# A seventh gather buffer, and tile 0's expert sum placed ahead of tile 1's first pairs

**Trace summary.** One profiled execution on the slowest core, in us unless ns is written; L12 is line 12 of the kernel. 1 busy time (PEld: TensorE's weight loads), 2 busy tenths in 40 slices (PEclk: granted clock), 3 DMA queues, 4 the chain that ended last, 5 costly groups with the idle time before them and its releaser, 6 DMA issues. The chain is left out here.

```text
span 1565.2 us, 17793 instructions
## 1 busy us (share of the span) xinstructions
PE 1251.6 (80%) x6212; PEld 871.7 (56%) x6212; DVE 898.7 (57%) x1790; ACT 481.5 (31%) x1177; POOL 284.4 (18%) x295
## 2 busy tenths in 40 slices
PE   6998899998778847756856656877689997988996
PEld 3887576653323317655733523654359994746772
DVE  1866367577799856679969876544432534511001
ACT  2103432333323325334434732211132233611112
POOL 0121013344434432223212231221100000000000
PEclk6999899999999988978878877999989999999998
DMA  9991049999999998999998999999958665366883
GB/s 349 374 340 64 28 159 426 427 426 427 426 427 427 427 397 338 426 404 372 398 422 369 371 362 386 405 425 425 410 210 302 214 213 217 108 210 247 294 310 122
DMA packets 71987, 512.00 MB, mean 327 GB/s; under 512 B 8144, under 2 KB 8288, under 8 KB 10976
## 3 DMA queue, kind: packets, MB, share of 16 engines
q0 software_dynamic: 40400, 290.46, 45.3%
q1 hardware_dynamic: 30496, 216.78, 36.7%
q10 hardware_dynamic: 1008, 3.67, 0.7%
HBM read 509.83 MB, written 1.05 MB: 326 GB/s over the span
## 5 line engine op out<-in xcount | busy, mean ns | idle before, releaser
L1004 PE MATMUL bank<-arena,diag 128*128 128x512 f32 x512 | 240.9, 620 | 51.1 <-ACT diag L1485 51.1
L1029 PEld LDWEIGHTS bank<-act_t,ring 128*128 128x128 f32 x2048 | 245.4, 200 | 45.5 <-issue 38.5
L1029 PE MATMUL bank<-act_t,ring 128*128 128x128 f32 x2048 | 249.4, 283 | 26.0 <-DMA ring<-in_weights 20.3
L2010 DVE SCALAR_TENSOR_TENSOR junk<-arena,bank 128x1024 f32<-128x1024 f32 x128 | 155.7, 1216 | 122.3 <-DMA arena<-in_experts,arena 122.0
L640 POOL DMA_INDIRECT arena<-in_experts,arena x128 | 129.9, 1015 | 431.2 <-DVE junk L2021 398.4
L1004 PEld LDWEIGHTS bank<-arena,diag 128*128 128x128 f32 x512 | 97.2, 197 | 187.0 <-issue 107.3
L2004 DVE SCALAR_TENSOR_TENSOR junk<-arena,bank 128x1024 f32<-128x1024 f32 x128 | 154.1, 1220 | 71.0 <-DMA arena<-in_experts,arena 67.4
L616 POOL DMA_INDIRECT arena<-in_experts,arena x128 | 127.7, 998 | 300.8 <-PE bank L1004 176.2
L2021 DVE SCALAR_TENSOR_TENSOR junk<-arena,junk 128x1024 f32<-128x1024 f32 x127 | 162.5, 1280 | 5.9 <-ACT arena L1505 5.8
L1039 PE MATMUL bank<-ring,act_t 128*128 128x256 f32 x576 | 131.1, 387 | 9.9 <-DMA ring<-in_weights 9.7
L1095 PE MATMUL bank<-ring,arena 128*128 128x512 f32 x256 | 116.0, 596 | 14.9 <-DMA ring<-in_weights 13.4
(11 more groups left out here) (284 smaller groups left out, 1609.5 us busy)
## 6 DMA issues: line engine op xcount, KB each, us to landing
ring<-in_weights SPq DMA_DIRECT2D x203, 1024.0 KB, 6.7
arena<-in_ada_weights POOLq DMA_DIRECT2D x16, 1024.0 KB, 7.9
arena<-in_experts,arena POOLq DMA_INDIRECT x256, 14.5
row<-in_rows_in ACTq DMA_DIRECT2D x6, 512.0 KB, 3.8
arena<-in_rpb POOLq DMA_DIRECT2D x4, 512.0 KB, 14.3
res<-in_x SPq DMA_DIRECT2D x1, 1024.0 KB, 10.6
arena<-in_ctx_in SPq DMA_DIRECT2D x1, 1024.0 KB, 9.4
arena<-in_keys_in POOLq DMA_DIRECT2D x1, 1024.0 KB, 8.4
```

What stands on the lines that cost most here:

```text
L1004: last = mm(bank(j), diag[:, k % 4, :], bufs[k % N_BUF][:, D + half * 512:D + half * 512 + 512], start=(k == 0), stop=(k == SLOTS - 1))
L1029: last = mm(b[:, at + m * P:at + m * P + P], w[:, c, m * P:m * P + P], act_t[:, c, t * P:t * P + P], start=(c == 0), stop=(c == C - 1))
L2010: v.scalar_tensor_tensor(junk[:, 0, :], bufs1[k % N_BUF1][:, 0:D], 1.0, x_nat_at(1), ALU.mult, ALU.mult, accum_out=dots[:, 1, k:k + 1]).th ...
```

**Starting point.**

| | us |
|---|---|
| median of 3 runs (1572.7 to 1577.41) | 1575.87 |
| the profiled execution, its own time | 1566.96 |
| its span in the trace | 1565.2 |
| PE busy | 1251.6 (80%) |
| DVE (VectorE) busy | 898.7 (57%) |
| ACT (ScalarE) busy | 481.5 (31%) |
| mean DMA rate over the span | 327 GB/s |
| tile 1's gathers issued | 555.0 to 1114.9 |
| a gather from issue to landing, min/median/max | 5.6/11.3/20.8 |

**Reference program.**

```python
def peer(h, w_q, sub_keys, u, v):            # per tile of 128 tokens
    ...                                      # experts (t,8,16) and weights g by two top-k
    u_e = u[experts]
    v_e = v[experts]
    a = gelu(einsum('td,thkd->thk', xb, u_e))
    return einsum('thk,thkd->td', (g * a), v_e)

x = x + g2 * peer(h2, ...)                   # end of block 1: "the expert sum is added"
x = rmsnorm(x, final_g)
u = rms_norm(x, norm_pre_mix)                # start of block 2
proj = u @ w_in                              # hq, hf, hi, hg, ...
lower_bounds = cumsum(softmax(hg_lb_logits)) # small, depends on no token
```

**Modification.**

- Tile 1's gathers get a seventh buffer, the scratch `junk` of 2048 elements per partition. The seventh gather waits until tile 0's last dot has been taken. The product of each tile 1 dot, which nobody reads, is written over the key in its own buffer instead of into `junk`; the running sum moves into one half of a former tile 0 buffer, and the row of `final_g` that tile 1's norm needs is loaded into a gather buffer after its last use, near the end of tile 0's MLP.
- On VectorE `add_peer` comes first, then pair 0's dots, the first norm's scaling, pair 1's dots, and the second norm's scaling. The values of pair 0 are added after `take_turned`, those of pair 1 with pair 2.
- ScalarE loads its square-root table ahead of the norms, and makes the factors of pairs 0 and 1 behind the norms.
- The small softmax of `lb_logits` moves to block 1's attention.

```diff
-N_BUF1 = 6
+N_BUF1 = 7
...
-        bufs1 = [keys] + [bufs[n] for n in TURN]
+        bufs1 = [keys] + [bufs[n] for n in TURN] + [junk.rearrange("p t d -> p (t d)")]
-        summed = junk[:, 1, :]
-        row1 = arena[:, BUF_AT + 5 * UNIT - D:BUF_AT + 5 * UNIT]
+        summed = arena[:, BUF_AT + 5 * UNIT - D:BUF_AT + 5 * UNIT]
+        ROW1_BUF = 1 + TURN.index(5)
+        row1 = bufs1[ROW1_BUF][:, 0:D]
...
+        EARLY = 2
-            return [g for g in range(PAIRS) if g * N_BEATS // PAIRS == beat]
+            return [g for g in range(EARLY, PAIRS) if g * N_BEATS // PAIRS == beat]
... # GpSimd, gathers of tile 1
-                elif k < N_BUF1:
+                elif k <= len(TURN):
                     last = TURN[k - 1]
                     pool.wait_ge(freed[last], len(range(last, SLOTS, N_BUF)))
+                elif k < N_BUF1:
+                    pool.wait_ge(dots_ready, SLOTS)
... # ScalarE, block 1's attention
+            act.wait_ge(lb_ready, 1)
+            fn(lbt[:, 1:3, :], lbt[:, 1:3, :], ACT.Exp).then_inc(lb_ready, 1)
... # ScalarE, second_block, t == 0
-                    beat(t, 2)
+                    load_root()
                     first_norms(0)
                     next_row(1)
-                    act.wait_ge(freed[4], len(range(4, SLOTS, N_BUF)))
-                    act.dma_start(row1, rows_in[0:1, :].broadcast_to([P, D])).then_inc(row1_loaded, 16)
+                    for g in range(EARLY):
+                        pair_factors(g)
+                    beats[0] = EARLY
                     beat(t)
                     take_turned("u_t", t, "pre_mix")
-                if t == 0:
-                    act.wait_ge(lb_ready, 1)
-                    fn(lbt[:, 1:3, :], lbt[:, 1:3, :], ACT.Exp).then_inc(lb_ready, 1)
... # ScalarE, behind the MLP's hidden units
                 load_root()
+                if t == 0:
+                    act.wait_ge(freed1[ROW1_BUF], len(range(ROW1_BUF, SLOTS, N_BUF1)))
+                    act.dma_start(row1, rows_in[0:1, :].broadcast_to([P, D])).then_inc(row1_loaded, 16)
... # VectorE
             def second_dot(k):
                 dve.wait_ge(gathered1[k % N_BUF1], 16 * (k // N_BUF1 + 1))
                 dve.wait_ge(dots_ready, SLOTS + k)
-                v.scalar_tensor_tensor(junk[:, 0, :], bufs1[k % N_BUF1][:, 0:D], 1.0, x_nat_at(1), ALU.mult, ALU.mult,
+                key = bufs1[k % N_BUF1][:, 0:D]
+                v.scalar_tensor_tensor(key, key, 1.0, x_nat_at(1), ALU.mult, ALU.mult,
                                        accum_out=dots[:, 1, k:k + 1]).then_inc(dots_ready, 1)
...
+            def early_dots(g):
+                for k in range(g * GROUP, g * GROUP + GROUP):
+                    second_dot(k)
...
                     add_peer()
+                    early_dots(0)
...
                 norm_gained(3, 0, t, res[:, t, :], res[:, t, :]).then_inc(res_ready, 1)
+                if t == 0:
+                    early_dots(1)
                 hat_of(4, t, own_of[t].hat3)
... # VectorE, second_block, t == 0
-                    beat(t, 2)
                     first_norms(0)
+                    beats[0] = EARLY
                     beat(t)
                     take_turned("u_t", t, "pre_mix")
-                    ... (softmax of lb_logits, moved to block 1's attention)
-                beat(t, 8)
+                    for k in range(GROUP * (EARLY - 1)):
+                        second_value(k)
+                beat(t, 9)
```

More of the change, by code:

```diff
@@ L1864, in _ @@
                 .then_inc(scale_ready, 1)
+            lg = colset("lb_logits")
+            link(v.tensor_tensor(lbt[:, 0, :], lg[:, 0:8], lg[:, 8:16], ALU.max))
+            v.tensor_tensor(lbt[:, 1, :], lg[:, 0:8], lbt[:, 0, :], ALU.subtract)
+            v.tensor_tensor(lbt[:, 2, :], lg[:, 8:16], lbt[:, 0, :], ALU.subtract).then_inc(lb_ready, 1)
             dve.wait_ge(bias_masked, 1)
@@ L1888, in _ @@
                     na_normalise(k - 1)
+            dve.wait_ge(lb_ready, 2)
+            link(v.tensor_tensor(lbt[:, 3, :], lbt[:, 1, :], lbt[:, 2, :], ALU.add))
+            link(v.reciprocal(lbt[:, 0, :], lbt[:, 3, :]))
+            link(v.tensor_tensor(lbt[:, 4, :], lbt[:, 1, :], lbt[:, 0, :], ALU.mult))
+            link(v.tensor_scalar(lbt[:, 5, :], lbt[:, 4, :], -1.0, 1.0, ALU.mult, ALU.add))
             for k in range(2):
@@ L2017, in second_value @@
                 if k == 0:
+                    dve.wait_ge(freed[4], len(range(4, SLOTS, N_BUF)))
                     last = v.tensor_scalar(summed, value, by, None, ALU.mult)
@@ L2153, in first_norms @@
                         dve.sem_inc(emptied[bank_of[JOB["x_nat", 1] + half]], 1)
-                    link(v.tensor_tensor(junk[:, 0, :], summed, gate_row2, ALU.mult))
-                    v.tensor_tensor(res[:, 1, :], res[:, 1, :], junk[:, 0, :], ALU.add).then_inc(res_ready, 1)
+                    link(v.tensor_tensor(summed, summed, gate_row2, ALU.mult))
+                    v.tensor_tensor(res[:, 1, :], res[:, 1, :], summed, ALU.add).then_inc(res_ready, 1)
                 norm_gained(3, 0, t, res[:, t, :], res[:, t, :]).then_inc(res_ready, 1)
+                if t == 0:
+                    early_dots(1)
                 hat_of(4, t, own_of[t].hat3)
```

**After the run.** Run time went down by 0.9%.

The changed kernel takes 1558.74 us (median of 8 runs, 1551.06 to 1568.02) against 1574.24 us of the kernel before (8 runs, 1571.1 to 1577.41): ratio 0.991, 95% interval 0.9883 to 0.9937, so by the ratio 14.2 us less, with 9.9 to 18.4 in the interval (the two medians lie 15.5 us apart). That is faster, as forecast; the forecast gain was about 10 us. The median lies 0.3 us under the stated range of 1559 to 1573 us; the ratio applied to 1575.87 us, the time of the kernel before that the forecast started from, gives 1561.7, inside it.

A forecast was written before the change was run, and what follows sets the result against it. DMA was taken to bound the kernel from the seam to the end of tile 0's MLP. About 8 us at the seam plus 2.5 us from the seventh buffer made about -10 us: 1566 us, range 1559 to 1573.

The forecast's parts named there:

- What bounds the stretch: From the seam to the end of tile 0's MLP, DMA sets the pace, at 425 GB/s late in that stretch.
- The restart: At the seam between the tiles, TensorE resumes near 583.5 us, 9.5 us earlier, and the weights stream with it.
- about 8 us gained there: At the seam, DMA's 9.9 us hole from 580 to 600 us is filled except for perhaps 2 us.
- 2.5 us for the seventh buffer: Tile 1's gathers get about one gather more of lead, 1 MB at 425 GB/s, for dips after the seam.
- strongest way to the other side: Weights run ahead, gathers refill later, the seam's hole only moves; VectorE's 122.0 us waits grow a tenth: 1588 us; slower 0.04.
- where 2 had been forecast: At the seam, gather refills pause behind the transposed tile, so DMA keeps perhaps 2 us of its hole.
- The dots in the waits of the norm chain: Between sum and TensorE's restart, four dots cost 4.9 us, mostly inside ScalarE waits; estimated 1 us added to 9.65 us.

**Why the prediction was right, and which step was off.**

**What bounds the stretch: right.** It was said that from the seam to the end of tile 0's MLP the kernel lives on DMA. Six kernels were run: before, changed, the new order alone, the seventh buffer alone, the change without dots between the norms, and the new order with five buffers. In all of them this stretch moved 220 to 222 MB, at 374 to 399 of the 425 GB/s seen late in it, and its last dot of tile 1 waited for its gather. What differed was the time that the DMA stream lacked against 425 GB/s, from 34 to 71 us, called holes here.

**The restart: right.** TensorE's restart was put 9.5 us earlier; counted from the start of tile 0's last value matmuls, called the seam's start here, it came 9.8 us earlier.

**What the restart is worth: wrong.** The step that failed is what the forecast made of the restart, "about 8 us gained there", with 2.5 us for the seventh buffer. The runs turn this round. With the new order alone and six buffers the kernel took 1570.81 us against 1575.42 us (ratio 0.9979, interval 0.9956 to 1.0001); with the seventh buffer alone, in the old order and with TensorE restarting as late as before, it took 1566.07 us (ratio 0.9935, interval 0.9917 to 0.9953). The main cause of the measured 0.991 is the seventh buffer. In the traces, one execution of each, it brings tile 1's last dot 8.8 us sooner in the old order and 8.2 us in the new; the new order brings it 2.3 us sooner with six buffers and 1.7 us with seven. In the timed runs too the order is the smaller part: by itself its interval just reaches 1, and on top of the buffer it takes the ratio from 0.9935 to 0.991, with intervals that overlap; an estimate from these ratios is 3 to 4 us, where 8 had been forecast. That the total came out near the forecast was luck: one term was too large and the other too small.

**Why the early restart is not kept.** The new order lets weights start 10 us sooner, but with pair 0's values behind the transposed tile the first refilling gather goes out 18.7 us after the seam's start, with six buffers and with seven, where it had gone out after 12.2 us before; from then on gathers queue beside weights. With the new order and six buffers the DMA rate from 580 to 600 us rose only from 215 to 272 GB/s, and the ninth dot of tile 1 came no sooner than before (37.3 against 37.5 us after the seam's start). This is what the forecast had named as its strongest way to the other side, a hole that is only moved: VectorE's waits for tile 1's gathers rose from 122.0 to 128.0 us, half of the tenth that was feared, but the time did not grow. TensorE goes on behind the MLP 8.85 us after the start of tile 1's last dot in all six kernels, so weights that run ahead of the gathers earn nothing there. In the finished change the rate rose to 328 GB/s: the hole of (425-215)/425 x 20 = 9.9 us kept (425-328)/425 x 20 = 4.6, where 2 had been forecast.

**Why one buffer is worth more than one transfer.** It was priced at 1 MB at 425 GB/s, 2.5 us. In the MLP one dot follows the other every 4.92 us. From 1080 to 1100 us of the kernel before the gathers' queue moved 4.22 MB and the weights' queue 4.26, so about one unit of weights goes between two gathers (2 x 1.049 MB / 425 GB/s = 4.93 us). The Trainium skill, in DMA: Bandwidth & Descriptors, section Queues, rings and completion order, says that each DMA engine takes turns between the queues that have work. The trace agrees, with nearly equal bytes of the two queues. So a gather that has landed before the MLP saves 4.9 us of the gathers' time in it. The step can be read off VectorE's timeline at the MLP's start. Before, six dots run ahead of the MLP without a wait and the seventh, at 998.40, waits; with seven buffers seven run. The sixth dot and the next, first before, then changed (with its eighth), then with the seventh buffer alone:

```profile
991.16 1.21 DVE L2010 SCALAR_TENSOR_TENSOR junk<-arena,bank 128x1024 f32<-128x1024 f32 x1
...
998.40 1.22 DVE L2010 SCALAR_TENSOR_TENSOR junk<-arena,bank 128x1024 f32<-128x1024 f32 x1 [4.82 <-DMA arena<-in_experts,arena]
```

```profile
983.29 1.22 DVE L2028 SCALAR_TENSOR_TENSOR arena<-arena,bank 128x1024 f32<-128x1024 f32 x1
...
985.63 1.22 DVE L2028 SCALAR_TENSOR_TENSOR arena<-arena,bank 128x1024 f32<-128x1024 f32 x1
...
990.07 1.22 DVE L2028 SCALAR_TENSOR_TENSOR arena<-arena,bank 128x1024 f32<-128x1024 f32 x1 [2.02 <-DMA arena<-in_experts,arena]
```

```profile
989.06 1.22 DVE L2015 SCALAR_TENSOR_TENSOR arena<-arena,bank 128x1024 f32<-128x1024 f32 x1
...
991.40 1.21 DVE L2015 SCALAR_TENSOR_TENSOR arena<-arena,bank 128x1024 f32<-128x1024 f32 x1
```

Counted from the seam (569.07, 568.04 and 571.00), the buffer alone has the sixth dot 4.0 us sooner than before and the seventh 8.9; the whole change has them 6.8 and 11.7 us sooner. The step is 4.9 us both times. So about half of the 8.8 us of the buffer alone is won at this place; the other 4.0 us are won ahead of it, and no single place is shown for them.

Of the 10.5 us by which the change shortens the stretch, 7.3 us are fewer holes (41.1 to 33.8) and about 3 us are bytes that the stretch no longer moves (221.89 MB before, 220.76 after). Of these, 0.52 MB are the row of `final_g`, now loaded behind the stretch, and 0.58 MB are weights. The row was moved in the run of the order alone and in that of the buffer alone too; by an estimate from its bytes, 0.52 MB / 425 GB/s, it is up to 1.2 us of what each of them shows against the kernel before, and none of the 8.2 us between seven and six buffers in the new order.

**The dots in the waits of the norm chain: no gain.** With the four dots in it and the table loaded ahead, the way from the sum's start to TensorE's restart was put 1 us longer than the old 9.65 us; it took 11.1 us (571.03 to 582.15), 1.5 us longer. With both pairs moved behind the transposed tile TensorE restarted 2.8 us sooner still, and the kernel took 1559.98 us (ratio 0.9905, interval 0.9885 to 0.9925), not to be told from the change.

**What stays open.** Per buffer the price is not constant. In the new order five buffers took 1602.81 us (ratio 1.0179) and the last dot came 32.5 us later than with six, six against seven only 8.2 us. The lost time lies in the holes (71.2 against 39.6 us), most of it ahead of the MLP, and VectorE's waits for gathers from 680 to 1000 us rose from 22.2 to 47.7 us; why the sixth buffer is worth four times the seventh was argued from VectorE's fixed order, not shown. Nor was an eighth buffer tried. The moved softmax, the early table load and the moved row of `final_g` were not run by themselves.

**The two profiled executions differ by less than the timed runs.** The spans fell by 7.6 us (1565.2 to 1557.6), the medians by 15.5. The order of work in the last part, tile 1's block 2, is the same in both, but in one stretch the granted clock differed. Windows of that stretch, before and changed (the column before the last two is the clock):

```profile
1296.00:1303.80 7.80, 7.00 (x58) 4.67 (x57) 5.48 (x9) 3.32 (x8) 0.00 (x0) 1.00 0.85 359
```

```profile
1285.00:1295.30 10.30, 9.85 (x59) 6.10 (x51) 5.54 (x9) 3.02 (x7) 0.00 (x0) 0.71 0.61 256
```

At the lower clock three groups of matmuls took 4.00, 1.97 and 1.94 us, where before they took 2.74, 1.09 and 1.07: 3.0 us of the 10.5 are lost again in that one execution. The Trainium skill, in TensorE: Matmul & The Clock Gate, section Part 1: The HAM clock gate, gives the clock two levels, 1.2 and 2.4 GHz. The mean of 0.71 over this stretch agrees with a part of it at each. Just ahead of it TensorE had waited 1.86 us for a unit of weights, against 1.96 us in the kernel before, where the clock stayed; why it fell in one and not in the other is open. Moreover the profiled execution of before, 1566.96 us, lies under all 8 runs timed with it (1571.1 and more). So the traces tell where the time went, and the ratio of the timed runs how much it was.

**What to carry to other kernels.**

Where two streams share a saturated DMA, ask which of them the end of the stretch waits for; an earlier start of the other earns little. Price one more buffer of the lagging stream by at least the time between two of its own landings in the shared stretch (4.92 us here), not by its bytes at the full rate (2.5 us); here even that was about half of what the seventh buffer gave (8.2 to 8.8 us). Test an order and a buffer apart: a sum that comes out right can be two wrong terms.

**What was not expected of the hardware.**

Taking one buffer away cost far more than adding one gained: with five, six and seven gather buffers in the same order the ratios were 1.0179, 0.9979 and 0.991 (steps of 0.0200 and 0.0069), tile 1's last dot came 592.5, 560.0 and 551.8 us after the seam's start (steps of 32.5 and 8.2), and the mean DMA rate over the stretch was 374, 395 and 399 GB/s. In the MLP, from 1080 to 1100 us, the one core drew 425 GB/s before and 424 after the change, shared almost evenly between the indirect gathers of GpSimd and the plain loads of SyncE (4.22 and 4.26 MB before, 4.25 and 4.19 after).
